# Values of two heads issued together, in alternating column halves, in the joined attention and projection stage

### What does this kernel compute?

```python
def core(qb, qp):                       # one block of 128 queries
    s = jnp.einsum('bqhcd,bkhcd->bchqk', qb, k_all).astype(f32) * scale
    bias = jnp.take(t5_table, _t5_bucket(kpos[None, :] - qp[:, None]), axis=0)
    s = s + jnp.transpose(bias, (2, 0, 1)).astype(f32)
    p = _masked_softmax(s, _chunk_mask(qp, kpos))
    w = p[:, 0] - lam * p[:, 1]
    return jnp.einsum('bhqk,bkhd->bqhd', w.astype(v_all.dtype), v_all)
...
z = jnp.einsum('bld,dc->blc', h, lp['w_in'])
...
y, conv_new = _causal_dwconv(xqkv, conv_buf, conv_w)
```

### Which lines change?

The values of both heads of a pair are issued in one block, after the turns of the second head: for every key tile first head 0, then head 1, each into its own half of the PSUM partitions (and so of the array's columns). The turned weights get a second buffer, one per head. The semaphore that counts finished values counts pairs, not heads, and the waits on it are adapted. Number, shape and type of the matmuls stay the same.

```diff
-            PTb = at("diff_PT", [P, SEQ], R(24, 16384))
+            PTb = (at("diff_PT_even", [P, SEQ], R(24, 16384)), at("diff_PT_odd", [P, SEQ], 9088))
...
-                        def values(v):
-                            pair, i, e = att[v]
-                            hh = 2 * pair + e
-                            pe.wait_ge(pt_done, n_turn[v + 1])
-                            if e == 0 and v >= 2:
-                                pe.wait_ge(o_done, v // 2)
+                        def values(m):
+                            pair, i = divmod(m, PT_TILES)
+                            pe.wait_ge(pt_done, n_turn[2 * m + 2])
+                            if m >= 1:
+                                pe.wait_ge(o_done, m)
                             for t in range(i + 1):
-                                mm = pe.matmul(PS[64 * e:64 * e + 64, 5, 0:P], dv[:, t, hh * HD:(hh + 1) * HD],
-                                               PTb[:, t * P:(t + 1) * P], start=(t == 0), stop=(t == i))
+                                for e in range(2):
+                                    hh = 2 * pair + e
+                                    mm = pe.matmul(PS[64 * e:64 * e + 64, 5, 0:P], dv[:, t, hh * HD:(hh + 1) * HD],
+                                                   PTb[e][:, t * P:(t + 1) * P], start=(t == 0), stop=(t == i))
                             mm.then_inc(av_done, 1)
...
-                            if v >= 1:
-                                values(v - 1)
+                            if v >= 2 and v % 2 == 0:
+                                values(v // 2 - 1)
...
-                        values(U - 1)
+                        values(HALF - 1)
...
-                            if j == 0 and v >= 1:
-                                act.wait_ge(av_done, v)
-                            act.copy(PTb[:, ts.start * P:ts.stop * P],
+                            if j == 0 and v >= 2:
+                                act.wait_ge(av_done, v // 2)
+                            act.copy(PTb[v % 2][:, ts.start * P:ts.stop * P],
...
-                            act.wait_ge(av_done, 2 * (m + 1))
+                            act.wait_ge(av_done, m + 1)
```

### What does the profiler show before the change?

The page is one execution under the profiler, slowest core; times in us unless marked ns, Lnnn a source line. Parts: engine busy times, 40 slices in busy tenths (PEclk is TensorE's granted clock), DMA queues, the critical chain, the costliest instruction groups (busy, mean ns, idle before and its releaser), DMA issues. The chain is left out here.

```text
span 3635.3 us, 57209 instructions
## 1 busy us (share of the span) xinstructions
PE 3325.8 (91%) x23900; PEld 3075.7 (85%) x23900; DVE 2013.1 (55%) x3500; ACT 908.0 (25%) x1662; POOL 885.6 (24%) x780
## 2 busy tenths in 40 slices
PE   5988989798999999999988889987899999999996
PEld 4866876587999999999987678756889999999996
DVE  7466435474455566555655644445645556556556
ACT  3244124333211111111233322342332111111111
POOL 2221120112322222222332201201133222222222
PEclk9999999798999999999989999987999999999998
DMA  6621222201111111111163212312011111111112
GB/s 208 183 78 61 84 73 91 72 9 39 39 44 39 46 41 41 35 47 41 34 192 120 78 56 73 112 40 79 13 39 39 41 42 46 35 47 41 41 41 74
DMA packets 121076, 232.70 MB, mean 64 GB/s; under 512 B 33892, under 2 KB 82788, under 8 KB 117416
## 3 DMA queue, kind: packets, MB, share of 16 engines
q1 hardware_dynamic: 120808, 228.93, 19.4%
HBM read 174.34 MB, written 54.18 MB: 63 GB/s over the span
## 5 line engine op out<-in xcount | busy, mean ns | idle before, releaser
L260 PE MATMUL PS<-h_split,w_split 128*128 128x384 f32 x3072 | 1068.4, 348 | 28.2 <-PEq L198 16.1
L262 PE MATMUL PS<-h_split,w_split 128*128 128x384 f32 x3072 | 1045.2, 340 | 0.0
L261 PE MATMUL PS<-h_split,w_split 128*128 128x384 f32 x3072 | 1041.8, 339 | 0.0
L255 POOL TENSOR_TENSOR w_split<-w_full,w_split 128x1024 fp32r<-128x1024 f32 x194 | 472.1, 2434 | 1047.3 <-ACT w_split L247 1047.3
L260 PEld LDWEIGHTS PS<-h_split,w_split 128*128 128x128 f32 x3072 | 587.2, 191 | 50.4 <-issue 36.7
L261 PEld LDWEIGHTS PS<-h_split,w_split 128*128 128x128 f32 x3072 | 583.8, 190 | 2.3 <-issue 0.6
L262 PEld LDWEIGHTS PS<-h_split,w_split 128*128 128x128 f32 x3072 | 583.8, 190 | 0.0
L247 ACT CAST w_split<-w_full 128x1024 fp32r<-128x1024 f32 x194 | 201.8, 1051 | 1320.5 <-PE PS L262 1181.7
L2279 DVE TENSOR_TENSOR x<-x,PS 128x384 f32<-128x384 f32 x528 | 285.7, 553 | 178.2 <-PE PS L262 176.5
L260 PE MATMUL PS<-ffn_act,w_split 128*128 128x384 f32 x1056 | 367.4, 348 | 8.2 <-POOL w_split L255 7.1
L261 PE MATMUL PS<-ffn_act,w_split 128*128 128x384 f32 x1056 | 357.0, 338 | 0.0
(11 more groups left out here) (385 smaller groups left out, 4889.3 us busy)
## 6 DMA issues: line engine op xcount, KB each, us to landing
w_full<-in_w_up SPq DMA_DIRECT2D x88, 512.0 KB, 3.3
w_full<-in_w_down SPq DMA_DIRECT2D x44, 512.0 KB, 3.3
w_full<-in_w_in SPq DMA_DIRECT2D x38, 512.0 KB, 3.4
kq_keep<-split_rows SPq DMA_DIRECT2D x128, 128.0 KB, 2.4
kq_row<-kq_keep SPq DMA_DIRECT2D x32, 512.0 KB, 4.3
x<-x_keep SPq DMA_DIRECT2D x2, 4608.0 KB, 14.8
w_full<-in_w_out SPq DMA_DIRECT2D x16, 512.0 KB, 3.2
gdn_y<-y_keep SPq DMA_DIRECT2D x2, 3456.0 KB, 12.8
```

What stands on the lines that cost most here:

```text
L255: pool.tensor_tensor(ws[:, n % SSLOTS, 1, 0:w], wf[:, n % WSLOTS, 0:w], ws[:, n % SSLOTS, 0, 0:w].bitcast(F32), ALU.subtract).then_inc(w_l ...
L260: pe.matmul(out, w_hi, a_hi, start=first, stop=False)
L261: pe.matmul(out, w_hi, a_lo, start=False, stop=False)
L262: return pe.matmul(out, w_lo, a_hi, start=False, stop=last)
```

### How fast was the old version?

| what | before |
|---|---|
| time, median of three | 3636.01 us |
| profiled execution, time / span | 3637.06 / 3635.3 us |
| TensorE busy (matmul) | 3325.8 us, 91% of the span |
| VectorE / ScalarE / GpSimd busy | 55% / 25% / 24% |
| mean granted TensorE clock | 0.954 |
| joined stage, first layer, 140 to 375 us: TensorE / VectorE / ScalarE busy | 201.50 / 143.15 / 90.88 us |
| same stretch, granted clock | 0.98 |

### What happened to the run time?

Run time went down by 0.88%.

The changed kernel takes 3603.02 us (median of four runs, 3601.95 to 3606.43) against 3634.62 us for the kernel before in the same comparison (four runs, 3628.3 to 3636.9): 31.6 us less, ratio 0.9912 with a 95% interval of 0.9891 to 0.9934.

The account below looks back on a forecast made before the run. The prediction held that TensorE and the attention chain bound each other in the joined stage. A 34 us gain less 8 us of waits and 2 us of low clock gave 3636 - 24 = 3612 us, between 3598 and 3626.

Parts of the forecast that it names:

- The cycle and where the gain falls: Joined stage: TensorE time before the turns lengthens the cycle one for one; gain nearly whole on odd cycles, even about unchanged.
- the slack of 1.5 us: Joined stage: VectorE's maxima were done at 235.49 us, the exponential started at 236.97, leaving VectorE about 1.5 us.
- The gross gain: Values of the joined stage: 576 records, each 0.059 us cheaper at the latent stage's pace, 34 us at most.
- The waits given back: Odd cycles: turns wait for combined weights behind two convolution taps, 1 to 2 us in perhaps three cycles per layer, about 8 us.
- The lowered clock: TensorE's idle share rises; a few more spells at a low granted clock cost about 2 us.
- 34 - 10 = 24 us: Whole kernel: joined-stage saving after about a third is taken back moves the end, 3636 - 24 = 3612 us.

### Why was the prediction right?

**The main cause.** Two values matmuls that write different 64-column halves of the array run at the same time when they stand next to each other in TensorE's program. In the changed kernel the two heads' matmuls start within 0.01 us of each other, a pair every 0.11 us, and TensorE's time in the values of the joined stage fell from 77.0 to 40.5 us over both layers. With the same order, place and buffers but both heads in one column half (the second head then left out of the result), the kernel took 3635.11 us against 3636.01 us (ratio 0.9991, interval 0.9976 to 1.0007); with different halves it takes 3603.02 us against 3634.62 us.

The Trainium skill's page "TensorEngine Tiling (Array Packing)", section "Key Properties", says that different tiles of the array can load weights and multiply in parallel; the trace agrees, with the starts 0.01 us apart.

**The cycle and where the gain falls: right.** The forecast held that TensorE's time ahead of the turns lengthens the attention cycle one for one, and that odd steps, which lose their values, would shrink while even steps keep their length. One odd step went from 8.68 to 6.80 us and the even step beside it from 8.90 to 8.91 us; TensorE's wait for the exponentials stayed at 1.16 us. The 1.9 us saved are more than the slack of 1.5 us that the forecast gave VectorE. That slack was misread: it set the second map's maximum (done at 235.49 us) against the first map's exponential (236.97). The second map's own exponential started at 238.07 before, so its slack was 2.6 us; in the changed kernel 0.7 us of it is left (233.34 to 234.04):

```profile
238.07 1.12 ACT L1411 ACTIVATE diff_P<-PS,diff_stat 128x1024 f32<-128x1024 f32 x1
...
232.11 1.23 DVE L1338 TENSOR_REDUCE diff_stat<-PS 128x1 f32<-128x1024 f32 x1
...
234.04 1.12 ACT L1412 ACTIVATE diff_P<-PS,diff_stat 128x1024 f32<-128x1024 f32 x1
```

The first row is from the kernel before, the other two are from the changed one.

**The gross gain: right in kind, a little low.** Forecast were 34 us at most, from the pace of the latent attention stage of the same kernel, which already alternated (0.065 us a record against 0.124). Measured were 77.0 - 40.5 = 36.5 us, so the bound did not hold: counted to the start of the next matmul and with the blocks at the lower clock, the 576 records cost 0.134 us each before and 0.070 after.

**The waits given back: near in sum, partly by luck.** Forecast were 8 us, because odd steps no longer hide late combined weights, where convolution taps occupy VectorE. The waits of the turns for these weights went from 1.5 us (0.77 + 0.76) to 11.7 us (5.92 + 5.75), 10.1 us more. But of the 5.92 us of the first layer, 2.61 came in the last step, where no product is left to cover the chain (0.53 us before the change), and only 1.18, 1.00 and 0.48 behind runs of two, three and two taps; the rest are two short waits. The forecast had named the taps alone: they cost about 5 us over both layers, less than it held, and the last step, which it left out, added about 4.

**The lowered clock: about as forecast.** 2 us were taken off for more spells at the lower of TensorE's two clock levels (1.2 instead of 2.4 GHz). The granted clock over the two joined stages was 0.98 and 0.97 before, 0.97 and 0.96 after; in the clock records of the traces 23.9 us lie at the lower level before and 28.8 us after, with TensorE at work in 23.4 and 26.3 us of them. There a pair of values records takes 0.21 us (351.06 to 351.27) instead of 0.11, so by this estimate about 1.5 us more were lost. Much of it stands in the turns, which got 2.0 us dearer over both layers: in the last step TensorE had been idle for 2.61 us, the granted clock was 0.50 from 347.6 us on, and four turns took 1.09 us (348.39), where before the change they took 0.63 (364.21).

**The step that made the forecast 8 us too cautious.** It counted only the values and what would be given back: 34 - 10 = 24 us. It left out that half as many blocks of values break into the projection products. The products took 223.5 us before and 218.7 us after, 4.8 us less. Both ends of such a break stand in the rows of the kernel before: the last product ahead of a block kept TensorE 0.62 us (231.75 to 232.37) and the first one behind it 0.63 (234.04 to 234.67), where the product before them took 0.53 (231.22 to 231.75). For 32 blocks fewer over both layers, 0.19 us each make 6 us, an estimate. The other kernels measured bear it out. With half of the time that the products ran at the lower clock taken off (an estimate too), they took 218.3 us in both kernels with 32 blocks a layer (the one before, and the one that alternates the halves by key tile) and 212.9 to 213.6 us in the three with 16 (the changed one, the one that issues head after head, and the one that alternates in one half). Where two products stood between the heads, so that only half of 32 blocks came right behind products, they took 215.7 us. Why a product beside such a block takes longer was not tested.

Turns cost 2.0 us more and scores 0.4 us less. The sum for the stage is 36.5 - 10.4 + 4.8 - 2.0 + 0.4 = 29.3 us, where 10.4 us is all idle time added. The remaining 2 us between the stage and the 31.6 us of the whole lie within the spread of the untouched stages.

**What of the change was needed.** The values left in their old place, with one buffer, but each head's key tiles alternating between the halves (the odd tiles then left out of the sum) gave 3619.18 us against 3636.01 us, and a joined stage 23.5 us shorter over both layers, where the whole change made it 29.2 us shorter. So the halves act without the move; the move lets every tile find a partner in the other head and halves the number of blocks. The forecast did not part these two, and did not need to.

### What carries over to other kernels?

Where matmuls fill only 64 of the 128 columns, put neighbours in TensorE's program into different column halves; here that nearly halved TensorE's time in the values (77.0 to 40.5 us), while the same alternation inside one half gave nothing. Look for a stage of the same kernel that already does it: here its pace per record gave the gain in the values to within a tenth. Ask then what the matmuls had covered: here the waits for combined weights took back 10 of 36 us, and about 2 us of that in each layer came in the last step, where no filler work was left. Ask also what the blocks had broken up: half as many of them made the products around them 4.8 us cheaper.

### What did the runs show of the hardware that was not expected?

With all values of head 0 issued ahead of all values of head 1 in one block, the gain was not gone but more than half kept (3617.95 us against 3636.01 us). Head 1's first matmul started at 238.15 us, ahead of three matmul records of head 0 that stand before it in the program (238.25, 238.36, 238.47): here TensorE ran three records ahead into the free column half. With two full-width products between the two heads this vanished, and the kernel took 3642.24 us against 3634.03 us. So a control that only reorders work may keep part of the overlap; here it went when both heads wrote the same half, and when full-width matmuls stood between them.

On the Trainium skill's page "TensorE: Matmul & The Clock Gate", section "The mechanism", matmuls start and end strictly in program order; by the starts in this trace that does not hold for two column halves, and the measurement decides.
